# Eight prompt shares with a program each in place of six, in a hybrid decoder step on eight cores

**Profiler page.** The page is one execution under the profiler, slowest core; times in us unless marked ns, Lnnn a source line. Parts: engine busy times, 40 slices in busy tenths (PEclk is TensorE's granted clock), DMA queues, the critical chain, the costliest instruction groups (busy, mean ns, idle before and its releaser), DMA issues. The chain is left out here.

```text
span 765.6 us, 13790 instructions; the slowest of 8 cores (738.1 to 765.6 us)
## 1 busy us (share of the span) xinstructions
PE 675.3 (88%) x5661; PEld 491.1 (64%) x5661; DVE 416.2 (54%) x802; ACT 291.9 (38%) x559; POOL 165.5 (22%) x205
## 2 busy tenths in 40 slices
PE   1978898899979999999989996678899999999983
PEld 0544456577765558866656564468877777777882
DVE  3648234466763231436878776335578666664322
ACT  3535222355641210233444344434544444444300
POOL 1326130030200000002222322415633222220111
PEclk9999899689989998999999898569999999999997
DMA  8883120324324020231102202255137556765001
GB/s 222 232 270 105 48 83 25 111 88 141 96 92 142 1 83 1 70 114 56 54 6 66 93 1 95 61 158 190 41 127 220 168 179 179 222 212 198 2 17 52
DMA packets 27798, 82.73 MB, mean 108 GB/s; under 512 B 5641, under 2 KB 10658, under 8 KB 27436
## 3 DMA queue, kind: packets, MB, share of 16 engines
q1 hardware_dynamic: 26854, 78.92, 33.1%
q0 software_dynamic: 864, 2.76, 1.1%
HBM read 78.22 MB, written 3.45 MB: 107 GB/s over the span
## 5 line engine op out<-in xcount | busy, mean ns | idle before, releaser
L238 DVE TENSOR_TENSOR share_f_w_cut<-share_f_w_raw,share_f_w_cut 128x1024 bf16<-128x1024 f32 (+1 forms) x60 | 89.5, 1529 | 34.1 <-ACT share_f_w_cut L230 34.1
L250 PE MATMUL share_f_ps<-share_f_h_in,share_f_w_cut 128*128 128x296 bf16 (+2 forms) x384 | 105.1, 279 | 2.3 <-DVE share_f_hf L2035 1.7
L251 PE MATMUL share_f_ps<-share_f_h_in,share_f_w_cut 128*128 128x296 bf16 (+2 forms) x384 | 105.1, 279 | 0.0
L252 PE MATMUL share_f_ps<-share_f_h_in,share_f_w_cut 128*128 128x296 bf16 (+2 forms) x384 | 105.1, 279 | 0.0
L238 POOL TENSOR_TENSOR share_w_cut<-w_raw,share_w_cut 128x1536 bf16<-128x1536 f32 (+1 forms) x20 | 53.2, 2663 | 119.8 <-ACT share_w_cut L230 119.7
L230 ACT ACTIVATE share_f_w_cut<-share_f_w_raw 128x1024 bf16<-128x1024 f32 (+1 forms) x60 | 65.5, 1135 | 32.6 <-PE share_f_ps L252 29.0
L250 PE MATMUL share_m_ps_u<-share_w_cut,share_x_hi 128*128 128x384 bf16 (+7 forms) x224 | 68.5, 306 | 3.8 <-PEq L196 3.8
L251 PE MATMUL share_m_ps_u<-share_w_cut,share_x_hi 128*128 128x384 bf16 (+7 forms) x224 | 68.4, 305 | 0.0
L252 PE MATMUL share_m_ps_u<-share_w_cut,share_x_lo 128*128 128x384 bf16 (+7 forms) x224 | 68.2, 305 | 0.0
L250 PE MATMUL share_f_ps<-share_f_hidden,share_f_w_cut 128*128 128x296 bf16 (+2 forms) x242 | 58.5, 259 | 0.0
L251 PE MATMUL share_f_ps<-share_f_hidden,share_f_w_cut 128*128 128x296 bf16 (+2 forms) x242 | 58.5, 259 | 0.0
(11 more groups left out here) (330 smaller groups left out, 1656.3 us busy)
## 6 DMA issues: line engine op xcount, KB each, us to landing
share_f_w_raw<-in_weights SPq DMA_DIRECT2D x44, 512.0 KB, 4.7
share_f_w_raw<-in_weights SPq DMA_DIRECT2D x16, 704.0 KB, 5.3
w_raw<-in_weights SPq DMA_DIRECT2D x10, 768.0 KB, 5.0
share_a_bias_then_probs<-in_share_bias SPq DMA_DIRECT2D x18, 413.0 KB, 3.3
w_raw<-in_weights SPq DMA_DIRECT2D x14, 512.0 KB, 3.8
share_p_x_tok_then_unit<-in_share_x_rows SPq DMA_DIRECT2D x9, 512.0 KB, 8.0
share_mix<-in_share_x_turned SPq DMA_DIRECT2D x6, 512.0 KB, 8.6
w_raw<-in_weights SPq DMA_DIRECT2D x4, 640.0 KB, 4.9
```

The lines of the kernel that those rows point to most:

```text
L238: (engine or self.nc.vector).tensor_tensor(cut[:, 1, half * n:half * n + n], self.raw(p)[0][:, 0:n], cut[:, 0, half * n:half * n + n], ALU ...
L250: pe.matmul(out, w_hi, x_hi, start=first, stop=False, skip_group_check=True)
L251: pe.matmul(out, w_hi, x_lo, start=False, stop=False, skip_group_check=True)
L252: return pe.matmul(out, w_lo, x_hi, start=False, stop=last, skip_group_check=True)
```

**Timings so far.**

| what | value |
|---|---|
| time, median of 3 runs | 768.29 us (764.84 to 769.01) |
| the profiled execution: its time, its span on the slowest core (core 3) | 767.43 us, 765.6 us |
| busy share of that core's span: TensorE / VectorE / ScalarE / GpSimd | 88% / 54% / 38% / 22% |
| spans of cores 1, 5 and 6 | 739.9, 739.6, 747.7 us |
| DMA traffic of core 3 | 82.73 MB, mean 108 GB/s |

**Reference program.**

```python
a = rms_norm(x, g_mix_pre)
z = a @ w_in                      # 1024 -> 3722: mLSTM q, k, v, o, gates; attention q, k, v
qk = silu(causal_conv(q and k of the mLSTM))          # 4 taps
h_m = mlstm_chunkwise(q, k, v, i, f, C0, n0, m0)      # 5 heads x 128; a state runs over ALL earlier tokens
h_a = dilated_attention(q, k, v)  # 6 heads x 64; windows (128,1), (512,4), (2048,16): needs earlier keys
x = x + rms_norm(concat(h_m, h_a) @ w_out)
x = x + rms_norm((silu(hf @ w_gate) * (hf @ w_up)) @ w_down)   # hf = rms_norm(x), hidden size 2816
```

**Patch.**

`OWN_TOKENS` holds pairs (cores in the share, own tokens of each). One line changes; every size in the programs is worked out from it.

```diff
-OWN_TOKENS = ((2, 320), (2, 288), (1, 256), (1, 224), (1, 192), (1, 160))
+OWN_TOKENS = ((1, 320), (1, 320), (1, 320), (1, 256), (1, 256), (1, 224), (1, 192), (1, 160))
```

**Effect.** The edit saved 0.72% of the run time.

The time after the change is 761.75 us (median of 11 executions, 756.92 to 814.28) against 766.62 us for the kernel before (median of 11, 764.63 to 842.99). The ratio is 0.9928, with a 95% interval of 0.9900 to 0.9956: 0.4 to 1.0% faster, some 5.5 us. 758 us had been forecast, with a range of 753 to 764.

A forecast was written before the change was run, and what follows sets the result against it. The prediction took the last core to end as the bound, each core mostly TensorE-bound. Core 7 at 755.2 us replacing core 3 at 765.6 saves 10.4 us, so 768.3 becomes about 758 us, between 753 and 764.

The forecast's parts named there:

- Core 3 leaves the critical place, core 7 takes it: Last core to end: core 3, finishing 256 tokens instead of 288, stops being last; core 7 at 755.2 us becomes last.
- The end falls by 10.4 us, from core 3's 765.6 to core 7's 755.2: End of the last core: 10.4 us less, which takes the kernel from 768.3 to about 758 us.
- Each core is bound by TensorE through most of its span, so own and earlier tokens are what counts: All cores: TensorE bounds most of each span, nothing is exchanged, so own and earlier token counts set the time.
- Core 2 ends near 750 us, 9 us of it for the wider far chunk, and just under the others: Core 2: core 0's 738.1 us plus some 9 us for 192 wider key matmuls, and perhaps a few more.
- Core 3 must end well ahead of core 4: Core 3: as many own tokens as core 4, 256 earlier tokens fewer, so it ends well ahead of 752.2 us.
- The danger that core 2's wide chunk costs 30 us: Core 2, mLSTM wait or lower clock: 30 us over core 0 instead of 12, time about 770 us; no separate chance.
- The place of a program in the branch tree: Start of each core's program: the prediction does not mention it and gives it no size.

**Why the forecast held, and which of its steps missed.**

The main cause of the outcome: cores 2 and 3 stopped being able to end last, and core 7, which the change leaves alone, ended where it had ended before. Before, the last core ended at 763.8 us in the median of 19 executions. With cores 2 and 3 struck out of those same executions the last of the remaining six ends at 760.0 us, and after the change the last of all eight ends at 759.8. With eight programs but 288 own tokens left on core 3 the kernel took 764.84 us and showed no gain (ratio 0.9992); with only the second pair of cores parted it took 762.38 (ratio 0.9960, 0.9922 to 0.9999), within the noise of the change's 0.9928.

- *Core 3 leaves the critical place, core 7 takes it.* Right: core 3 ended at 705.9 us in the profile, and core 7 was last in 6 of 9 executions, core 4 in 3.
- *The end falls by 10.4 us, from core 3's 765.6 to core 7's 755.2.* This was the mis-sized term: it measured 4.0 us (763.8 to 759.8 for the last core), and 5.5 us by the ratio of the times. The two spans were those of a single execution, and they were taken as properties of the cores. Over 19 executions core 3's median is 757.9 us and core 7's 759.1; 765.6 was high for the one and 755.2 low for the other. That core 3 came out last there was luck of the draw: core 7 was last in 6 of the 19, and the same sum on one of those would have given no gain at all. The profile of before had the warning in it: cores 2 and 3 ran one and the same program and stood at 757.8 and 765.6, so equal work already differed by 7.8 us. Core 7 itself did not get slower: 759.1 before, 759.0 after.
- *Each core is bound by TensorE through most of its span, so own and earlier tokens are what counts.* That fits the end of core 3 before, where TensorE has 26% of the span on the chain of work that ended last and VectorE 1%. It doesn't fit the end of core 7, which now sets the time: VectorE has 11% there and TensorE 8%, and VectorE's share is mostly the splitting of the FFN weights, whose amount doesn't depend on the tokens.
- *Core 2 ends near 750 us, 9 us of it for the wider far chunk, and just under the others.* It did stay off the end, but the size was not right: its median is 741.0 us. Core 1, which has the same own tokens and also one leg in the branch tree (a leg is a place where a core goes past the other half of the programs), has 739.7, so 112 more earlier tokens cost about 1 us; they stay within one tile of 128 rows. The forecast had added up 192 key matmuls whose records are 50 ns longer each. But records overlap: at nearly one granted clock, 0.96 and 0.97, the key stage with its 72 took 38.9 us on core 1 and 40.7 on core 2 from its first matmul to its last, 1.8 us more. In the mLSTM's heads, with the other 120, nothing shows: 118.8 to 120.6 us on core 2 in four profiles, 120.6 to 121.4 on cores 0 and 1. The granted clock there was 0.90 on core 2 and 0.86 or 0.87 on cores 0 and 1; what raised it, and whether it alone paid for the wider records, is not shown.
- *Core 3 must end well ahead of core 4.* Right, but no size had been given. 29.5 of its 59.7 us are the attention stage, which lost its third query tile: with three tiles forced on the new size the core ended at 730.1 us instead of 705.9, part of it perhaps by a lower clock (0.83 and 0.96 in that stage). Another 20.4 us are the FFN. This step doesn't show in the time.
- *The danger that core 2's wide chunk costs 30 us* did not come: core 2 never ended later than 748.8 us in the nine executions.
- The place of a program in the branch tree was put at nothing. Core 4 went from two legs to one by the change, cores 1, 3 and 5 got one more, and core 7 kept three. Core 4's median stayed all the same (756.3 and 756.4 us), so the term didn't spoil the sum. It need not be small: with the programs in another order, core 7 at one leg, core 7's median was 753.7 us instead of 759.0 and the kernel took 756.78 us instead of 761.75.

What stays open is why the two cores of the old pair moved against each other (when one was at 763 to 768 us, the other was most often at 752 to 757), and what decides in which execution a core's attention stage gets the lower clock.

**What to carry to other kernels.**

Where the time is that of the slowest of several cores, list the cores' spans over many executions before you price a change to one of them: what it gives is the fall of the highest span, which here was 4 us for two cores that themselves lost 18 and 48 in the median, because two others had ended within 3 us of them. Two cores that run the same program are a free measure of how much one profile's spans can be trusted. And look for steps when work is cut into shares: own tokens cost by the tile in the attention (three tiles or two), and tokens ahead by the tile too (112 more within one tile cost 1 us, 288 more over three further tiles some 50), while the weights that each core splits cost the same whatever its share.

**What the runs showed of the hardware that was not expected.**

The place of a program in the branch tree sets when a core starts. GpSimd's idle time ahead of its first instruction in the program is 1.8 to 2.8 us with no leg taken past the other half of the programs, 8.1 to 10.4 with one, 13.6 to 17.3 with two, and 19.0 to 23.1 with three, over the kernels profiled here: in the mean 6 to 7 us for each leg, though the branch is only a comparison in the kernel's text. The Trainium skill, page "Runtime: NRT & Kernel Launch", section "Instruction fetch mechanics", says that a taken branch whose target lies outside the pages at hand has to fetch the target's page by DMA before execution goes on; the late starts agree with that in direction, and no run here shows the fetch itself. With core 7 moved from three legs to one and core 4 from one to none, the kernel took 756.78 us instead of 761.75; the intervals of the two ratios overlap, but core 7 ended between 751.2 and 755.7 us there and between 755.1 and 762.6 in the change. How much of a leg reaches a core's end differs: with eight programs of the old sizes one more leg put core 3's first instruction off by 5.9 us and its end by 1.9, and in the reordered tree one leg fewer let core 6 start 7.8 us earlier (16.5 and 8.7 us in the profiles) and end as much earlier in the median (746.7 and 739.0 us).

Leaving the tree costs too. From VectorE's last instruction to the end of the span, core 7 takes 3.4 us as the tree's last program (758.47 to 761.9 us) and 7.5 us elsewhere (744.90 to 752.4); core 3 takes 7.2 us in the change and 3.4 us once it is the last. Over the kernels profiled here the last program takes 3.4 to 3.5 us and all others 7.2 to 9.1. That it is the way past the programs behind them which costs the others 4 us or more fits the code, but no run parts it. VectorE's last line on core 7 in the change and with the programs reordered (start, duration):

```profile
758.00 0.47 DVE L2044 TENSOR_TENSOR share_f_out<-share_f_out,share_f_x 128x168 f32<-128x168 f32 x1
```

```profile
744.43 0.47 DVE L2044 TENSOR_TENSOR share_f_out<-share_f_out,share_f_x 128x168 f32<-128x168 f32 x1
```

The granted clock of TensorE can differ in one stage of one program from execution to execution: core 4's attention stage took 53 us at 0.92 and 60 to 61 us at 0.80, with the same work. How much of the spans' swing comes from it, the kept profiles don't tell.
